# Expert loop: low weight parts in place, four slots of high parts, SwiGLU in three VectorE operations

## What was changed

- The low part of a tile is written over the raw tile itself (`gu_lo`, `dn_lo` are `WR` at the raw tile's place), so `w_lo` is gone; a place of the ring is now free for the next load when the last matmul on its low part is done (`w_used` in place of `lo_ready` in SyncE's waits).
- `w_hi` has four slots in place of two. ScalarE waits for the slot's former tile four tiles back, and VectorE no longer waits for TensorE before a low part.
- In a turn ScalarE and VectorE now do the tiles 3 to 7 of gate/up, then 0 to 2 of down, then the sigmoid and the first SwiGLU operations, then down's tile 3 and the tiles 0 to 2 of the next expert's gate/up.
- SwiGLU has three VectorE operations in place of four. The up half of the bias has 1 added once, ahead of the loop, so that the clip is to -6 and 8 and gives up + 1; the sigmoid reads the gate unclamped from PSUM; min(gate, 7) x sigmoid is one operation, and the product is held to 7 x sigmoid(1.702 x 7) in the last one.

```diff
--- before.py
+++ after.py
@@ -42,6 +42,8 @@
 BLK = KD * 512
 CAP = SEQ
 SKIP = 1 << 20
+HI_SLOTS = 4
+SILU_MAX = 7.0 / (1.0 + math.exp(-1.702 * 7.0))
 
 
 C_IDENT, C_ONES, C_UPPER, C_NEGM, C_STRICT = 0, 128, 256, 384, 512
@@ -129,6 +131,7 @@
         w_in_hi = [w_in_view(WR, SLOTS + s) for s in range(2)]
         XTH = w_in_view(WR, SLOTS + 2)
         gu_tile = [W[:, k * 2 * FE:(k + 1) * 2 * FE] for k in range(KD)]
+        gu_lo = [WR[:, k * 2 * FE:(k + 1) * 2 * FE] for k in range(KD)]
         dn_tile = [W[:, (2 * KD + k) * FE:(2 * KD + k + 1) * FE] for k in range(KF)]
         LT = W[:, 0:2048].rearrange("p (h n) -> p h n", h=HB)
         KB = W[:, 2048:4096].rearrange("p (h n) -> p h n", h=HB)
@@ -158,8 +161,7 @@
             PT = sf("PT", [P, 4, SEQ])
             DT = sf("DT", [P, 12, SEQ])
             VT = sf("VT", [P, NT, SEQ])
-        w_hi = sb("w_hi", [P, 2, TW], F32R)
-        w_lo = sb("w_lo", [P, 2, TW], F32R)
+        w_hi = [sb(f"w_hi{j}", [P, TW], F32R) for j in range(HI_SLOTS)]
         xh, xl, ah, al = (sb(n, [P, KD, P], F32R) for n in ("xh", "xl", "ah", "al"))
         ET = sb("ET", [P, 4, FE])
         g_t, u_t, s_t, y_t = (ET[:, j, :] for j in range(4))
...
@@ -290,6 +292,7 @@
         dn_d = w_down[0].rearrange("e (q j p) n -> e q p j n", p=P, j=2)
         dn_raw = [W[:, (KD + q) * TW:(KD + q + 1) * TW] for q in range(KF // 2)]
         dn_pair = [t.rearrange("p (j n) -> p j n", j=2) for t in dn_raw]
+        dn_lo = [WR[:, (KD + q) * TW:(KD + q + 1) * TW] for q in range(KF // 2)]
 
         dn_last = gu_tile[0:KF // 2]
 
@@ -396,7 +399,7 @@
             def load_gate_up(e, before):
 
                 for k in range(KD):
-                    sp.wait_ge(lo_ready, before + k + 1)
+                    sp.wait_ge(w_used, before + k + 1)
                     sp.dma_start(gu_tile[k], gu_d[e, k]).then_inc(ld_gu[k], 16)
                     if k == 2:
                         sp.wait_ge(w_used, before + 1)
@@ -404,7 +407,7 @@
 
             def load_down(e, before):
                 for q in range(KF // 2):
-                    sp.wait_ge(lo_ready, before + q + 1)
+                    sp.wait_ge(w_used, before + q + 1)
                     sp.dma_start(dn_pair[q], dn_d[e, q]).then_inc(ld_dn[q], 16)
 
             load_gate_up(1, 0)
@@ -414,13 +417,13 @@
                 load_gate_up(i + 1, gu_at(i))
                 load_down(i, dn_at(i - 1))
             for q in range(KF // 2):
-                sp.wait_ge(lo_ready, gu_at(NE - 1) + q + 1)
+                sp.wait_ge(w_used, gu_at(NE - 1) + q + 1)
                 sp.dma_start(dn_last[q].rearrange("p (j n) -> p j n", j=2), dn_d[NE - 1, q]).then_inc(ld_x0[q], 16)
 
             sp.wait_ge(extra_ready, 1)
             n_extra = sp.value_load(extra_i[0:1, 32:33], min_val=0, max_val=15)
             with sp.If(n_extra > 0):
-                sp.wait_ge(lo_ready, NE * BLOCK_TILES)
+                sp.wait_ge(w_used, NE * BLOCK_TILES)
                 with sp.Fori(0, n_extra) as j:
                     e = sp.value_load(extra_i[0:1, bass.ds(j, 1)], min_val=0, max_val=NE - 1)
                     row = sp.value_load(extra_i[0:1, bass.ds(j + 16, 1)], min_val=0, max_val=NE * CAP - P)
...
@@ -805,16 +808,16 @@
                     pe.wait_ge(hi_ready, at + k + 1)
                     for x in (xh, xl):
                         for n in range(4):
-                            last = mm(bank[n], x[:, k, :], w_hi[:, k % 2, n * 512:(n + 1) * 512],
+                            last = mm(bank[n], x[:, k, :], w_hi[k % HI_SLOTS][:, n * 512:(n + 1) * 512],
                                       start=False, stop=False)
                     last.then_inc(hi_used, 1)
                     pe.wait_ge(lo_ready, at + k + 1)
                     for n in range(4):
-                        last = mm(bank[n], xh[:, k, :], w_lo[:, k % 2, n * 512:(n + 1) * 512],
+                        last = mm(bank[n], xh[:, k, :], gu_lo[k][:, n * 512:(n + 1) * 512],
                                   start=False, stop=(k == KD - 1))
                     last.then_inc(w_used, 1)
 
-            def down(i, at):
+            def down(i, at, lows=dn_lo):
                 pe.wait_ge(al_ready, i + 1)
                 pe.wait_ge(y_evac, i + 1)
                 for q in range(KF // 2):
@@ -824,14 +827,14 @@
                         for a in (ah, al):
                             for n in range(2):
                                 last = mm(bank[4 + n], a[:, k, :],
-                                          w_hi[:, q % 2, j * FE + n * 512:j * FE + (n + 1) * 512],
+                                          w_hi[q][:, j * FE + n * 512:j * FE + (n + 1) * 512],
                                           start=(k == 0 and a is ah), stop=False)
                     last.then_inc(hi_used, 1)
                     pe.wait_ge(lo_ready, at + q + 1)
                     for j in range(2):
                         k = 2 * q + j
                         for n in range(2):
-                            last = mm(bank[4 + n], ah[:, k, :], w_lo[:, q % 2, j * FE + n * 512:j * FE + (n + 1) * 512],
+                            last = mm(bank[4 + n], ah[:, k, :], lows[q][:, j * FE + n * 512:j * FE + (n + 1) * 512],
                                       start=False, stop=(k == KF - 1))
                     last.then_inc(w_used, 1)
 
...
@@ -1110,9 +1113,12 @@
                 act.wait_ge(xgt_mm, i + 1)
                 A(xh[:, :, :], six_seven, ACT.Copy).then_inc(xh_ready, 1)
 
-            def sigmoid(i):
-                act.wait_ge(g_ready, i + 1)
-                A(s_t, g_t, ACT.Sigmoid, scale=1.702).then_inc(sig_ready, 1)
+            def sigmoid(i, at):
+
+                act.wait_ge(w_used, at + KD)
+                if not isinstance(i, int) or i:
+                    act.wait_ge(act_ready, i)
+                A(s_t, PS[:, 0:2, :].rearrange("p b n -> p (b n)"), ACT.Sigmoid, scale=1.702).then_inc(sig_ready, 1)
 
             def acts_out(i):
                 act.wait_ge(at_mm, i + 1)
@@ -1129,10 +1135,10 @@
 
                 for k in range(first, last):
                     act.wait_ge(loads[k], i * 16 + 16)
-                    if not isinstance(at, int) or at + k >= 2:
-                        act.wait_ge(hi_used, at + k - 1)
-                        act.wait_ge(lo_ready, at + k - 1)
-                    A(w_hi[:, k % 2, :], raws[k], ACT.Copy).then_inc(hi_ready, 1)
+                    if not isinstance(at, int) or at + k >= HI_SLOTS:
+                        act.wait_ge(hi_used, at + k + 1 - HI_SLOTS)
+                        act.wait_ge(lo_ready, at + k + 1 - HI_SLOTS)
+                    A(w_hi[k % HI_SLOTS][:, :], raws[k], ACT.Copy).then_inc(hi_ready, 1)
 
             def hi_gu(i, at, first, last):
                 hi_parts(i, gu_tile, ld_gu, at, first, last)
@@ -1148,32 +1154,34 @@
             act.wait_ge(st_x1, 16 * (NT + 1))
             A(junk[:, 0:1], one_c[:, :], ACT.Copy).then_inc(y_evac, 1)
             hi_gu(0, gu_at(0), 1, KD)
+            sigmoid(0, gu_at(0))
             rows_out(1)
-            sigmoid(0)
-
-            def turn(i, rows=True, first=False):
-                hi_gu(i, gu_at(i), 0, 2)
-                if first:
-                    hi_gu(i, gu_at(i), 2, KD)
-                    acts_out(i - 1)
-                else:
-                    y_out(i - 2, dn_at(i - 2))
-                    acts_out(i - 1)
-                    hi_gu(i, gu_at(i), 2, KD)
-                hi_dn(i - 1, dn_at(i - 1), 0, 2)
-                if rows:
-                    rows_out(i + 1)
-                sigmoid(i)
-                hi_dn(i - 1, dn_at(i - 1), 2, 4)
-
-            turn(1, first=True)
+            hi_gu(1, gu_at(1), 0, KD)
+            hi_dn(0, dn_at(0), 0, 3)
+            sigmoid(1, gu_at(1))
+            acts_out(0)
+            rows_out(2)
+            hi_dn(0, dn_at(0), 3, 4)
+            hi_gu(2, gu_at(2), 0, 3)
             with act.Fori(2, NE - 1) as i:
-                turn(i)
-            turn(NE - 1, rows=False)
-            hi_dn_last(0, 2)
+                y_out(i - 2, dn_at(i - 2))
+                acts_out(i - 1)
+                hi_gu(i, gu_at(i), 3, KD)
+                hi_dn(i - 1, dn_at(i - 1), 0, 3)
+                sigmoid(i, gu_at(i))
+                rows_out(i + 1)
+                hi_dn(i - 1, dn_at(i - 1), 3, 4)
+                hi_gu(i + 1, gu_at(i + 1), 0, 3)
+            y_out(NE - 3, dn_at(NE - 3))
+            acts_out(NE - 2)
+            hi_gu(NE - 1, gu_at(NE - 1), 3, KD)
+            hi_dn(NE - 2, dn_at(NE - 2), 0, 3)
+            sigmoid(NE - 1, gu_at(NE - 1))
+            hi_dn(NE - 2, dn_at(NE - 2), 3, 4)
+            hi_dn_last(0, 3)
             y_out(NE - 2, dn_at(NE - 2))
             acts_out(NE - 1)
-            hi_dn_last(2, 4)
+            hi_dn_last(3, 4)
             y_out(NE - 1, DN_LAST)
             act.wait_ge(extra_ready, 1)
             n_extra = act.value_load(extra_i[0:1, 32:33], min_val=0, max_val=15)
...
@@ -1234,6 +1242,7 @@
```

(118 more changed lines are left out.)

## The computation

```python
def expert_block(args):
    xblk, e = args
    hgu = jnp.dot(xblk, w_gate_up[e]) + b_gate_up[e]
    gate = jnp.minimum(hgu[:, :D_EXPERT], SWIGLU_LIMIT)          # limit 7.0
    up = jnp.clip(hgu[:, D_EXPERT:], -SWIGLU_LIMIT, SWIGLU_LIMIT)
    act = (up + 1.0) * (gate * jax.nn.sigmoid(SWIGLU_ALPHA * gate))   # alpha 1.702
    return jnp.dot(act, w_down[e]) + b_down[e]
```

## Where the time went without the edit

| | |
|---|---|
| measured, median of 3 | 1815.77 us (1813.05 to 1816.91) |
| profiled execution, span | 1818.1 us |
| TensorE matmuls busy | 1694.6 us (93%) |
| VectorE busy | 1376.3 us (76%) |
| ScalarE busy | 1029.0 us (57%) |
| GpSimd busy | 242.2 us (13%) |
| low parts on VectorE, 383 | 873.6 us, 2288 ns each |
| high parts on ScalarE, 383 | 734.6 us, 1918 ns each |
| HBM over the span | 268 GB/s |
| main DMA queue | 453.28 MB, 67.3% of 16 engines |

### Profiler output for the unedited kernel

How to read it: one execution, slowest core, us unless ns; L and a number is a source line. 1 busy time by engine, 2 the same in 40 slices (tenths; PEclk the granted TensorE clock), 3 DMA queues, 4 the chain that set the end, 5 groups by cost and what they waited for, 6 DMA issues and landing times.

```text
span 1818.1 us, 21876 instructions
## 1 busy us (share of the span) xinstructions
PE 1694.6 (93%) x7508; PEld 1273.8 (70%) x7508; DVE 1376.3 (76%) x1052; ACT 1029.0 (57%) x831; POOL 242.2 (13%) x180
## 2 busy tenths in 40 slices
PE   5999977989888999999999999999999999999985
PEld 4766757964436777777777777777777777777752
DVE  4266525633427889988999889988999889988948
ACT  3244444021115677777767777777767777777733
POOL 0000102000130111111101111111111111111016
PEclk9998988999878999999999999999999999999988
DMA  7220022004418899999999999999999999999654
GB/s 235 93 93 0 1 105 81 0 1 197 177 15 318 309 364 345 351 347 364 353 348 349 355 361 345 347 344 360 363 344 351 354 361 347 353 353 359 250 199 162
DMA packets 105574, 470.56 MB, mean 259 GB/s; under 512 B 19634, under 2 KB 19762, under 8 KB 72340
## 3 DMA queue, kind: packets, MB, share of 16 engines
q1 hardware_dynamic: 95812, 453.28, 67.3%
q0 software_dynamic: 9728, 16.83, 2.5%
HBM read 463.34 MB, written 23.76 MB: 268 GB/s over the span
## 4 chain that ended last, share of the span: by engine, by line
PE 73%; DVE 13%; issue 7%; ACT 2%; SPq 2%; DMA 1%; POOL 1%; DVEq 0%; ACTq 0%; POOLq 0%
PE PS L808 26%; PE PS L813 13%; PE PS L476 5%; DVE w_lo L1567 4%; PE PS L834 4%; PE PS L826 4%; PE PS L793 3%; PE PS L700 3%; PE PS L474 2%; DVE ET L1582 2%; DVE xl L1592 2%; PE PS L803 2%; PE PS L502 1%; PE PS L615 1%; PE PS L605 1%
## 5 line engine op out<-in xcount | busy, mean ns | idle before, releaser
L1567 DVE TENSOR_TENSOR w_lo<-W,w_hi 128x2048 fp32r<-128x2048 f32 x383 | 873.6, 2288 | 116.9 <-ACT w_hi L1135 116.9
L1135 ACT ACTIVATE w_hi<-W 128x2048 fp32r<-128x2048 f32 x383 | 734.6, 1918 | 335.9 <-PE PS L808 223.8
L808 PE MATMUL PS<-w_hi,xh 128*128 128x512 f32 x1024 | 280.0, 395 | 0.0
L808 PE MATMUL PS<-w_hi,xl 128*128 128x512 f32 x1024 | 275.5, 391 | 0.0
L813 PE MATMUL PS<-w_lo,xh 128*128 128x512 f32 x1024 | 275.2, 391 | 0.0
L808 PEld LDWEIGHTS PS<-w_hi,xh 128*128 128x128 f32 x1024 | 191.2, 189 | 52.7 <-issue 13.6
L808 PEld LDWEIGHTS PS<-w_hi,xl 128*128 128x128 f32 x1024 | 193.4, 189 | 40.8
L813 PEld LDWEIGHTS PS<-w_lo,xh 128*128 128x128 f32 x1024 | 193.3, 189 | 40.4
L834 PE MATMUL PS<-w_lo,ah 128*128 128x512 f32 x512 | 149.2, 413 | 19.9 <-DVE w_lo L1567 19.9
L826 PE MATMUL PS<-w_hi,ah 128*128 128x512 f32 x512 | 163.2, 400 | 4.0 <-DVE al L1596 4.0
L826 PE MATMUL PS<-w_hi,al 128*128 128x512 f32 x512 | 159.6, 393 | 0.0
(11 more groups left out here) (282 smaller groups left out, 1892.6 us busy)
## 6 DMA issues: line engine op xcount, KB each, us to landing
W<-in_w_gate_up_dram SPq DMA_DIRECT2D x256, 1024.0 KB, 5.8
W<-in_w_down_dram SPq DMA_DIRECT2D x128, 1024.0 KB, 5.2
W<-in_w_in_dram SPq DMA_DIRECT2D x6, 2048.0 KB, 9.2
W<-y_rows SPq DMA_DIRECT2D x16, 512.0 KB, 10.5
W<-in_w_out_dram SPq DMA_DIRECT2D x1, 4096.0 KB, 13.0
W<-in_w_ple_gate_dram SPq DMA_DIRECT2D x2, 2048.0 KB
XA<-in_xT_dram SPq DMA_DIRECT2D x4, 512.0 KB, 7.0
W<-in_w_in_dram SPq DMA_DIRECT2D x4, 512.0 KB, 7.7
```

What stands on the lines that cost most here:

```text
L808: last = mm(bank[n], x[:, k, :], w_hi[:, k % 2, n * 512:(n + 1) * 512], start=False, stop=False)
L1135: A(w_hi[:, k % 2, :], raws[k], ACT.Copy).then_inc(hi_ready, 1)
L1567: V.tensor_tensor(w_lo[:, k % 2, :], raws[k], w_hi[:, k % 2, :].bitcast(F32), ALU.subtract).then_inc(lo_ready, 1)
```

## A guess before measuring

The prediction took TensorE to bound the expert loop, with a 1.2 us hole in each down projection. Removing 30 holes (36 us) and adding 1 us around the loop gave 1815.8 - 36 + 1 = 1781 us, range 1768 to 1797.

## Measured

New time over old: 0.970, so faster.

The changed kernel takes 1761.78 us (median of 4 runs, 1761.11 to 1762.79); the kernel before takes 1816.28 us on the same chip. The ratio is 0.970, with a 95% interval of 0.969 to 0.972: 54.5 us less.

The account below looks back on a forecast made before the run.

Parts of the forecast that it names:

- The hole is 1.2 us a turn: Down projection: TensorE's stage takes 12.08 us where four tiles at 2.72 us would take 10.88; 30 x 1.2 = 36 us gained.
- TensorE's own turn was taken as 36.0 us: Expert loop: TensorE needs 37.2 - 1.2 = 36.0 us a turn after the change and sets the turn.
- two slots let nothing be made ahead: Down projection before the change: a reason given for VectorE not keeping up, beside four SwiGLU operations and one remainder, about 1.2 us each.
- Around the loop nothing moves by more than about 1 us: Outside the turns: only the first remainder of activations, now behind two operations, and one add in the bias split change anything.
- the forecast's term of 1 us: Around the loop: 1 us added to the sum, with the first remainder of activations behind two operations of the next expert.
- VectorE then has 33.5 us of work in a turn: Expert loop after the change: 12 x 2.29 + 5 x 1.21 = 33.5 us on VectorE, against TensorE's 36.0 us.
- The danger of late loads: Weight transfers: later, bunched loads hold only about 345 GB/s, 37.9 us a turn, 1837 us; strongest way to slower (slower 0.05).

## Review

### Why the prediction had the direction right and the size wrong

**Main cause.** Before the change VectorE's queue between the end of gate/up and the transposes of the activations set the length of each turn: four SwiGLU operations, one remainder and three low parts, 12.35 us without idle time, with TensorE's transposes starting 0.13 us after the last. Each turn of 37.18 us held 1.56 us that TensorE did not need (the hole); the change brought it to 35.62 us. Two further kernels with the same room, with VectorE busy 193.6 us (old order) and 202.7 us (a fourth operation) of 214 us, have turns of 35.61 and 35.63 us, so what is left is TensorE's own work. 28 turns give 43.6 us of the 58.8 us between the two profiled executions (54.5 us between the medians).

**What each part is worth.** The parts overlap, since no more than 1.56 us can be gained in a turn:

| what was changed from the kernel before | turn, us | time, us |
|---|---|---|
| nothing | 37.18 | 1816.14 |
| one VectorE operation less | 36.04 | 1778.69 |
| low parts in place and four slots (the room) | 36.56 | 1793.31 |
| both of these, old order (on another chip, 1815.46 us before) | 35.61 | 1763.25 |
| in place, four slots, new order, four operations | 35.63 | 1765.78 |
| all (the change, timed again) | 35.63 | 1760.81 |

One operation less takes 1.14 us out of the queue. The room lets the queue start 0.62 us sooner. Together they would give 35.42 us, which is under TensorE's own 35.62 us, so there the gain ends. The new order does the same in another way: with the room and four operations it brings the turn from 36.56 to 35.63 us, and a fourth operation then costs no time in a turn. With the room and three operations it is not needed in a turn; it moves only the ends of the loop.

The Trainium skill, Perfetto Trace Analysis, section Optimization Strategy, says that the same gap coming back again and again on the engine that should be saturated can mean that there is too little room for the next tile. Here more room alone removed 0.62 us of the 1.56 us; the length of VectorE's queue counted for more, as one operation less (1.14 us) shows.

**"The hole is 1.2 us a turn": the term that was mis-sized.** The prediction took TensorE's hole in a turn as the length of the down stage, 12.08 us, less four tiles at 2.72 us. It was 1.56 us. The prediction measured on TensorE's weight loads and ended the stage at 1029.40 us, the end of the last one. The next weight load, of the transposes, began only at 1029.85, and the profile put that gap of 0.45 us down to issue:

```profile
1029.85 0.85 PEld L793 LDWEIGHTS PS<-C,ET 128*128 128x128 f32 x8 [0.45 <-issue]
```

It was no fixed cost: SwiGLU's last operation, which writes what the transposes read, ran until 1029.72; the same 0.13 us lie between the two with one operation less (1011.34 and 1011.47) and with the room alone (1020.00 and 1020.13). After the change 0.04 us of the gap are left (1006.96 to 1007.00). The matmul rows show no gap there, since they draw the four matmuls ahead of it until 1029.84; there the hole shows only as distance between starts, 12.51 us for the down stage before and 10.98 us after. 28 x 0.36 = 10 us of gain were missed so, and TensorE's own turn was taken as 36.0 us and is 35.62 us. A gap marked as issue, just behind an operation that writes what the next instruction reads, has to be looked at as a possible wait.

One of the two reasons that the prediction gave for the hole was too strong: that two slots let nothing be made ahead. The down projection's first low part ran from 1015.16 us, 2.2 us before the down stage began, and more room was worth only 0.62 us.

**"Around the loop nothing moves by more than about 1 us": wrong.** The two ends of the loop gave 7.1 + 8.1 = 15.2 us, against some 2 holes of 1.2 us less 1 us in the forecast, so about 14 us were missed here between these two executions. Ahead of expert 3:

- 1.4 us lie before the loop and differ from run to run.
- The wait before the second expert's gate/up fell from 4.73 to 2.75 us. It is 4.72 or 4.73 us in all kernels with the old order, so this is the new order (with four operations in the new order it is 4.01 us).
- Gate/up of the first expert, with its bias, ran in 25.1 us in place of 26.6 us, with TensorE's granted clock at 0.81 in place of 0.70 from 540 to 560 us. But it took 25.4 us with one operation less alone, and 24.8 to 25.2 us in the other four executions, so the 26.6 us may be this execution's and not the change's.
- Two down stages lost their hole. One gave part of it back, as its first remainder now stands behind two operations of the next expert (a wait of 3.36 us in place of 2.46 us, the forecast's term of 1 us, which was right).

At the end these rows of the kernel before:

```profile
1740.63 1.22 PE L826 MATMUL PS<-w_hi,ah 128*128 128x512 f32 x2 [4.03 <-DVE al L1596]
...
1757.36 8.62 PE L725 MATMUL PS<-W 128*128 128x512 f32 x16 [2.70 <-issue]
```

became

```profile
1686.78 0.74 PE L829 MATMUL PS<-w_hi,ah 128*128 128x512 f32 x2 [2.51 <-DVE al L1607]
...
1700.10 7.10 PE L728 MATMUL PS<-W 128*128 128x512 f32 x16 [0.50 <-issue]
```

and with one operation less alone they are

```profile
1700.67 1.22 PE L827 MATMUL PS<-w_hi,ah 128*128 128x512 f32 x2 [4.03 <-DVE al L1596]
...
1716.16 8.80 PE L726 MATMUL PS<-W 128*128 128x512 f32 x16 [2.90 <-issue]
```

- The last transposes and the wait for the last `al` take 3.77 us in place of 5.30 us (1.5 us). This too is the new order: the wait alone was 4.03 us and is 2.51 us, and with the old order and all else changed it is still 3.97 us.
- The last down stage but one lost its hole (1.6 us).
- The last down stage took 12.8 us in place of 14.0 us, at a granted clock of 0.87 in place of 0.78 (1.2 us). The shorter wait ahead of it does not explain this: behind the same wait of 4.03 us it took 12.6 us both with one operation less alone and with the room alone.
- The gap before the first block of the side branch is 2.2 us shorter, and that block took 7.10 us in place of 8.62 us, at a granted clock of 1.00 in place of 0.82 (1.5 us). The gap was 2.70 and 2.90 us in the two kernels that keep the low parts in tiles of their own, and 0.22 to 0.78 us in the five executions with the low parts in place; what fills it is not shown.

These add up to the 8.1 us, nearly. Three of the items at the two ends, 1.4, 1.5 and 1.2 us, are not shown to come from the change. Their sum, 4.1 us, is about the 4.3 us by which the two profiled executions differ more than the medians; so of what the medians show beyond the forecast (54.5 - 35 = 19.5 us), about half lies in the turns and half at the ends.

**"VectorE then has 33.5 us of work in a turn": right, nearly.** Over six turns it was busy 196.9 us in 214 us, 32.8 us a turn, since operations behind each other start a little before the one ahead ends. The Trainium skill, VectorE: DVE Perf Modes, in the section on the TRN2 errata, gives (N + 151) / 0.96 ns for a float32 tensor-tensor addition, 2291 ns for N = 2048. The trace agrees, with 2289 ns for the low part, a subtraction. For N = 1024 the formula gives an estimate of 1224 ns, and SwiGLU's tensor-tensor product in the kernel before took 1217 ns.

**The danger of late loads did not come.** The prediction feared that raw tiles loaded only after the last matmul on the low part would slow the transfers to 345 GB/s and the time to 1837 us. They ran at 368 GB/s over six turns, at a share of 0.97. A gate/up tile landed 6.4 us after its issue in place of 5.8 us, a down tile 6.9 us in place of 5.2 us, and no engine waited for one in that stretch.

### What to carry to other kernels

Measure a hole from the last useful instruction to the next one of the same engine, and see which engine's queue ends just before it, even where the profile says issue; the hole's size is the most that any number of remedies can give together. When several remedies work on one queue, take one operation out first: it alone gave 37.5 us here, of 54.5 us for the whole change. With that operation gone and room for work ahead, the order of the queue no longer mattered in a turn; with four operations it still did (36.56 and 35.63 us). Waits that come back at the loop's ends belong in the sum, and what a single profiled execution shows there is compared with others before it is put down to a change.

### What the runs showed of the hardware

Vector operations behind each other on VectorE start about 0.09 us before the recorded end of the one ahead: 1017.37, then 1018.50, with a length of 1.22 us; four low parts took 8.89 us and not 4 x 2.29 = 9.16 us. An operation taken out of a full queue was worth 1.14 us and not its 1.22 us.

After an idle stretch of 2.70 us the first block of the side branch ran in 8.62 us at a granted clock of 0.82, and after one of 2.90 us in 8.80 us at 0.80; after idle stretches of 0.22 to 0.78 us it ran in 7.10 or 7.11 us, at 1.00 in the changed kernel. The length of the idle stretch does not settle it everywhere: after the same wait of 4.03 us for `al` the last down stage took 14.0 us in the kernel before and 12.6 us in two others, at granted clocks of 0.78 and 0.88.
